# A gated decoder block on eight cores: convolution taps on GpSimd instead of TensorE, recurrence output with tokens on partitions, its norm's sum on VectorE

## Chip, cores and metric

One Trainium2 chip, all 8 cores, one program; core i takes half of one sequence of a batch of four (2,048 tokens each), with no exchange between cores. The metric is the device time in microseconds of the slowest core; lower is better.

## What is computed

```
h = rmsnorm(x, norm_mix_g)
q, f, i, g, c, b, xb, gate_a, gate_b = split(h @ w_in)      # 7 of 512 columns, 2 of 1024
# branch a: gated linear recurrence, 4 heads of 128
q = silu(q) * 128**-0.5 ; f = lb + (1 - lb) * sigmoid(f)
S_t = diag(f_t) S_(t-1) + (1 - f_t) i_t^T ; o_t = S_t^T q_t    # computed chunk by chunk
y_a = (rmsnorm_per_head(o, hg_norm_g) * silu(g)) @ w_branch_a
# branch b: short convolution, 3 taps per channel, causal
u = c * xb ; y = sum_k conv_w[k] * u[t - 2 + k]
y_b = (b * y) @ w_branch_b
x = x + (sigmoid(gate_a) * y_a + sigmoid(gate_b) * y_b) @ w_out
x = x + (silu(h2 @ w_gate) * (h2 @ w_up)) @ w_down            # h2 = rmsnorm(x, norm_ffn_g)
out = rmsnorm(x, norm_final_g)
```

D_MODEL is 1024, the feed-forward width 2816. Matmuls are in bfloat16 with float32 sums.

## The kernel before

The 2,048 tokens are four blocks of 512 (T), each block four chunks of 128 (CH). Weights stand in slabs of 128 x 4096 in a ring of eight places; SWDGE transfers on GpSimd's queue bring them (`load_next`, L630), and a place is filled again once `release` names it. Activations are mostly kept channels-on-partitions: `mm_fm` (L732 to L738) computes 128 channels x 512 tokens in 8 matmuls with the weight tile stationary and the normed input `hT` moving; `mm_tok` (L741 to L748) computes 128 tokens x 512 channels with `hT` stationary and the slab moving.

The order of work. First come `norm_gen` (tokens are loaded, normed, transposed by `transp`), and the passes `pf_gen`, `pv_gen`, `pt_gen`, which run the gate and the state over the previous half of the sequence. The convolution of blocks 0, 1 and 2 (`conv_gen`, L942) is put among them: block 0 beside a norm, then `pf_gen(3)`, then blocks 1 and 2 one behind the other. Then for each block: `dense_gen` (gates, values, q, g, `khat`), `core_gen` (the chunkwise recurrence) and, ahead of the next block's `dense_gen`, `onorm_gen` (the norm of the recurrence's output). The convolution of block 3 is merged with `core_gen(0)`; the half-merged gates `gates_gen(b-1, 0)` are merged with `core_gen(b)`. Behind that come the second half of the gates, the output projection (`d_gen`), and the feed-forward part.

`conv_gen` computes for each of four channel groups m the products c and xb and writes `u` (one buffer for all blocks, with two halo columns); then for each m the product b (8 matmuls), a ScalarE copy of it, three matmuls against diagonal 128x128 matrices `diagw` (built in `late_consts`, L706) on shifted `u` (L970), and a VectorE product into `yb_`.

`core_gen`'s `om` (L1113 to L1129) sums v and AT, and Sb and qin, into one bank with value channels on partitions, squares it on ScalarE and multiplies it with the norm's gain and `gsil` (L727 by `stt`). `onorm_gen` (L1145) sums the squares over partitions with a float32 matmul against ones for each chunk (L1149), takes Ln and Exp over all 512 columns on ScalarE, and multiplies into `og_`.

The order on each engine isn't the order in the source. A planner (`Prog.schedule`) places every operation by a price (`dur`), by its dependences, and by the PSUM banks: TensorE's product takes a bank when it is placed, all eight banks are shared, and one that isn't the oldest open TensorE operation is placed only if two banks stay free. Priorities follow the source's order, over a window of 48 available operations. It adds 0.06 us behind an operation for a successor on the same engine and 0.15 us for one on another. At run time each engine goes through its list in order and waits on semaphores, so an engine that reaches an operation whose input is late holds up everything behind it. The helpers give every operation the helper's line: L715 is any ScalarE activation, L719 `tensor_tensor`, L723 `tensor_scalar`, L727 `scalar_tensor_tensor`, L737 and L746 the matmuls of `mm_fm` and `mm_tok`, L764 the norm's transposes.

Of the kernel before, what the change touches and what calls it, by code (L numbers as in the profile page):

```python
# [397 lines left out]
def build_nc():  # L398
# [11 lines left out]
    with ExitStack() as st:  # L410
# [286 lines left out]
        def late_consts():  # L697
            P.op("dve", lambda E: E.tensor_copy(out=cmask[:], in_=mskf), reads=[b_mskf], writes=[b_cmask])
            P.op("dve", lambda E: E.memset(ones_f[:], 1.0), writes=[b_ones])
# [5 lines left out]
            for k in range(12):  # L705
                P.op("dve", lambda E, k=k: E.tensor_scalar(out=diagw[:, k, :], in0=ident[:], scalar1=cst[:, CW + k:CW + k + 1],  # L706
                                                           scalar2=0.0, op0=ALU.mult, op1=ALU.add),
                     reads=[b_ident, b_cst], writes=[b_diagw])

# [723 lines left out]
```

How the kernel before makes its waits and increments, by code:

```python
        def run(E, e):  # L300
            known = {}
            own = "P_" + e
            for i in self.order[e]:
                o = ops[i]
                need = {}
                for d in list(o.deps) + o.extra:
                    k, v = val[d]
                    if need.get(k, 0) < v:
                        need[k] = v
                for k, v in need.items():
                    if k == own and e == "pe":
                        continue
                    if known.get(k, 0) >= v:
                        continue
                    known[k] = v
                    E.wait_ge(self.sems[k], v)
                if o.chan is not None:
                    o.fn(E).then_inc(self.sems[o.chan], 16)
                else:
                    o.fn(E).then_inc(self.sems[own], 1)
            if e == "sp":
                for b in finals:
                    k, v = val[b.w]
                    if known.get(k, 0) < v:
                        known[k] = v
                        E.wait_ge(self.sems[k], v)
```

## Time and profile before

| | us |
|---|---|
| median of 3 runs | 1044.02 (1042.1 to 1044.39) |
| the profiled execution | 1040.56 |
| its span, slowest core (core 5) | 1038.9 |
| spans of the eight cores | 1034.0 to 1038.9 |
| TensorE busy | 1005.8 |
| VectorE busy | 463.7 |
| ScalarE busy | 414.9 |
| GpSimd busy | 23.2 |

The profile is of one execution on its slowest core. A matmul's own duration overlaps the next one's (a 128x512 matmul is shown with 379 ns, while eight of them take 1.73 us of the chain), so the pace is read from the chain of waits and not from the mean. Numbers after a wait name who ended it.

### The profile page before, as it was taken

What the parts mean: (1) busy time and instruction counts of PE and PEld (TensorE: products, weight loads), DVE (VectorE), ACT (ScalarE), POOL (GpSimd) and SP (SyncE); (2) the same over time, 40 slices, a digit from 0 to 9 for tenths busy, and PEclk for the clock granted to TensorE, in tenths of its full rate; (3) what the DMA queues carried; (4) which work ended last, traced back from release to release, by engine and by line L of the source; (5) the groups of instructions that cost most, each with busy time, mean ns of one, the idle gap of its engine ahead of it and who ended that gap; (6) DMA issues with size and microseconds to landing.
All of it is one profiled execution on the core that took longest, in us unless ns stands there. A gap on an engine that the chain in (4) does not pass through costs nothing.

```text
span 1038.9 us, 15069 instructions; the slowest of 8 cores (1034.0 to 1038.9 us)
## 1 busy us (share of the span) xinstructions
PE 1005.8 (97%) x5414; PEld 490.1 (47%) x5414; DVE 463.7 (45%) x651; ACT 414.9 (40%) x706; POOL 23.2 (2%) x49
## 2 busy tenths in 40 slices
PE   4799999999999999999999899999999999999997
PEld 4555545454545454444444444444444444444444
DVE  5777665576667576436564331212121121232223
ACT  3895743768677675233343321111111111111112
POOL 2000000000000000000000000000000000000000
PEclk9999999999999999999999999999999999999999
DMA  9993334033000262542337544020302216222211
GB/s 196 227 225 103 84 62 82 1 60 64 1 1 2 38 99 67 88 115 87 118 122 156 153 97 81 1 41 1 65 17 37 45 17 202 102 106 102 81 61 62
DMA packets 20233, 84.88 MB, mean 82 GB/s; under 512 B 2368, under 2 KB 2368, under 8 KB 16960
## 3 DMA queue, kind: packets, MB, share of 16 engines
q0 software_dynamic: 5904, 33.03, 19.3%
q1 hardware_dynamic: 14112, 50.62, 14.5%
q8 instruction: 45, 0.74, 0.3%
q14 instruction: 28, 0.23, 0.1%
q10 hardware_dynamic: 144, 0.26, 0.1%
HBM read 100.16 MB, written 16.78 MB: 113 GB/s over the span
## 4 chain that ended last, share of the span: by engine, by line
PE 93%; DMA 3%; ACT 2%; issue 1%; DVE 1%; SPq 0%; ACTq 0%; POOL 0%; DVEq 0%; POOLq 0%
PE pf L737 62%; PE pf L1284 15%; PE pf L746 9%; PE pf L764 2%; DMA ring<-x_prev 1%; PE pf L1149 1%; ACT arena L715 1%; DMA ring<-wall 1%; PE pf L970 1%; PE pf L795 1%; DVE arena L864 0%; PE pf L1121 0%; PE pf L830 0%; PE pf L1082 0%; PE pf L1101 0%
## 5 line engine op out<-in xcount | busy, mean ns | idle before, releaser
L737 PE MATMUL pf<-hT,ring 128*128 128x512 bf16 x2688 | 599.2, 379 | 2.3 <-ACT arena L715 1.9
L737 PEld LDWEIGHTS pf<-hT,ring 128*128 128x128 bf16 x2688 | 261.6, 98 | 314.4 <-issue 5.2
L1284 PE MATMUL pf<-ring,arena 128*128 128x512 bf16 (+1 forms) x726 | 152.2, 373 | 0.0
L715 ACT ACTIVATE arena<-pf 128x512 f32<-128x512 f32 (+3 forms) x164 | 99.0, 643 | 97.5 <-PE pf L737 86.1
L715 ACT ACTIVATE rtmp<-pf 128x512 f32<-128x512 f32 (+1 forms) x89 | 52.9, 595 | 186.8 <-PE pf L737 186.8
L1284 PEld LDWEIGHTS pf<-ring,arena 128*128 128x128 bf16 x726 | 71.0, 98 | 81.2
L719 DVE TENSOR_TENSOR arena<-rtmp,pf 128x512 bf16<-128x512 f32 (+1 forms) x69 | 46.9, 679 | 133.0 <-PE pf L737 128.2
L746 PE MATMUL pf<-ring,arena 128*128 128x512 bf16 x384 | 91.1, 384 | 3.7 <-DMA ring<-wall 3.4
L737 PE MATMUL pf<-arena,ring 128*128 128x512 bf16 x320 | 79.8, 379 | 0.9 <-ACT arena L715 0.9
L715 ACT ACTIVATE rtmp<-hT 128x1024 bf16<-128x1024 f32 (+2 forms) x18 | 17.3, 963 | 123.3 <-DVE hT L719 123.3
L719 DVE TENSOR_TENSOR arena<-arena 128x512 bf16<-128x512 f32 (+2 forms) x62 | 55.6, 897 | 23.1 <-ACT arena L715 20.8
L746 PEld LDWEIGHTS pf<-ring,arena 128*128 128x128 bf16 x384 | 37.5, 99 | 47.7 <-issue 6.1
L719 DVE TENSOR_TENSOR hT<-pf,hT 128x512 f32<-128x512 f32 (+1 forms) x33 | 22.3, 675 | 75.2 <-PE pf L1284 75.2
L715 ACT ACT_TABLE_LOAD x36 | 46.2, 1283 | 5.9 <-PE pf L1149 4.1
L727 DVE SCALAR_TENSOR_TENSOR arena<-arena,pf 128x512 f32<-128x512 f32 x44 | 30.1, 686 | 39.8 <-PE pf L737 33.6
L737 PEld LDWEIGHTS pf<-arena,ring 128*128 128x128 bf16 x320 | 30.1, 98 | 33.0 <-issue 1.5
L715 ACT ACTIVATE rtmp<-arena 128x1024 bf16<-128x1024 f32 (+1 forms) x24 | 25.3, 1053 | 45.9 <-DVE arena L727 45.9
L719 DVE TENSOR_TENSOR arena<-Wt,pf 128x512 bf16<-128x512 f32 x22 | 15.1, 688 | 60.0 <-PE pf L737 58.2
L719 DVE TENSOR_TENSOR hT<-pf,cst_sb 128x1024 bf16<-128x1024 bf16 x32 | 38.1, 1217 | 7.5 <-PE pf L764 7.5
L719 DVE TENSOR_TENSOR arena<-U,pf 128x512 bf16<-128x512 f32 x22 | 15.1, 687 | 58.1 <-PE pf L737 58.1
L630 POOL DMA_DIRECT2D ring<-wall x41 | 22.0, 538 | 830.0 <-PE pf L737 554.4
L715 ACT ACTIVATE arena<-ring 128x1024 bf16<-128x1024 f32 x32 | 33.8, 1056 | 15.2 <-PE pf L764 9.2
(96 smaller groups left out, 664.2 us busy)
## 6 DMA issues: line engine op xcount, KB each, us to landing
ring<-wall POOLq DMA_DIRECT2D x25, 1024.0 KB, 11.1
ring<-x_prev SPq DMA_DIRECT2D x16, 512.0 KB, 8.8
ring<-x_main SPq DMA_DIRECT2D x16, 512.0 KB, 4.7
arena<-x_main SPq DMA_DIRECT2D x16, 512.0 KB, 4.5
x1spill<-arena SPq DMA_DIRECT2D x16, 512.0 KB, 2.9
hT<-x1spill SPq DMA_DIRECT2D x16, 512.0 KB, 3.2
out<-hT SPq DMA_DIRECT2D x15, 512.0 KB, 2.6
ring<-wall POOLq DMA_DIRECT2D x6, 512.0 KB, 6.4
```

The costliest lines, as they stand in the source:

```text
L630: P.dma("pool", lambda E, s=s, idx=idx, a=a, z=z: E.dma_start(out=ring[s][:, a:z], in_=w_d[idx][:, a:z]), reads=need(gates[q]) if q < len( ...
L715: P.op("act", lambda E: E.activation(out=rs(out), in_=rs(in_), func=func, **kw), reads=reads, writes=writes, dur=dur, aset=ASET[func] if f ...
L719: P.op("dve", lambda E: E.tensor_tensor(out=rs(out), in0=rs(a), in1=rs(b), op=op), reads=reads, writes=writes, dur=0.17 + width(out, a, b) ...
L727: P.op("dve", lambda E: E.scalar_tensor_tensor(out=rs(out), in0=rs(a), scalar=s, in1=rs(b), op0=op0, op1=op1), reads=reads, writes=writes, ...
L737: last = E.matmul(pb(bk)[:, 0:ncol], lhsT=sl[:, o_:o_ + 128], rhs=rhs[:, c, :], start=(c == 0), stop=(c == kc - 1))
L746: last = E.matmul(pb(bk), lhsT=lhs(c), rhs=rhs_list[c], start=(c == 0), stop=(c == n - 1))
L764: last = E.transpose(out=tbv.res()[:, c * 128:(c + 1) * 128], in_=xs[:, c * 128:(c + 1) * 128], identity=ident[:])
L795: last = E.matmul(pb(bk)[:, c0:c0 + nc_], lhsT=sl[:, o_:o_ + 128], rhs=rhs[:, c, c0:c0 + nc_], start=(c == 0), stop=(c == 7), skip_group_c ...
L970: last = E.matmul(pb(by), lhsT=diagw[:, k * 4 + m, :], rhs=u[:, m, k:k + T], start=(k == 0), stop=(k == 2))
L1149: P.op("pe", lambda E, bk=bk, c=c: E.matmul(pb(bk), lhsT=ones_f[:], rhs=sqs[c][0], start=True, stop=True), reads=[b_ones, sqs[c][1]], writ ...
L1284: last = E.matmul(pb(bk)[:, 0:w], lhsT=act_v(c)[:, n * 128:(n + 1) * 128], rhs=rl[c], start=(c == 0), stop=(c == 21))
```

## The change

`diagw`, `ones_f` and the matmuls with them go. The convolution's taps become three `tensor_scalar` and two `tensor_tensor` operations on GpSimd for each channel group, in float32, and the product b is read straight from PSUM by VectorE. The b matmuls are given the tap sum as a read, though they don't use it. Scratch: the ScalarE copies of c go to a new pair of tiles `cvs`; the tap sums of blocks 0 to 2 go to the four tiles T10 to T13 (two pairs, alternating), those of block 3 to one pair `cv3`. The g slab is laid out for `mm_tok`, so that `gsil` has tokens on partitions; `om` swaps stationary and moving operands; the squares are summed along the free dimension on VectorE into `sso`; Ln and Exp run once on 128x16; the product is transposed back by TensorE, two chunks (eight 128x128 tiles) to a bank, and copied out by ScalarE with the gain as scale.

```diff
-        sp[nm] = [("rhs" if nm == "i" else "fm", "w_in", 0, 8, n * 512, 512, 0)]
+        sp[nm] = [("rhs" if nm in ("i", "g") else "fm", "w_in", 0, 8, n * 512, 512, 0)]
...
+        def pts(out, a, sc, reads, writes):
+            P.op("pool", lambda E: E.tensor_scalar(out=out, in0=a, scalar1=sc, scalar2=0.0, op0=ALU.mult, op1=ALU.add),
+                 reads=reads, writes=writes, dur=0.7)
+
+        def ptt(out, a, b, reads, writes):
+            P.op("pool", lambda E: E.tensor_tensor(out=out, in0=a, in1=b, op=ALU.add), reads=reads, writes=writes, dur=1.3)
...
             for m in range(4):
+                (a, b_a), (q, b_q) = tmps[0], tmps[1]
+                if len(tmps) > 2:
+                    (a, b_a), (q, b_q) = tmps[2 * (m % 2)], tmps[2 * (m % 2) + 1]
+                pts(a, u[:, m, 0:T], cst[:, CW + m:CW + m + 1], [b_u, b_cst], [b_a])
+                pts(q, u[:, m, 1:T + 1], cst[:, CW + 4 + m:CW + 5 + m], [b_u, b_cst], [b_q])
+                ptt(a, a, q, [b_a, b_q], [b_a])
+                pts(q, u[:, m, 2:T + 2], cst[:, CW + 8 + m:CW + 9 + m], [b_u, b_cst], [b_q])
+                ptt(a, a, q, [b_a, b_q], [b_a])
                 bb = F_()
-                mm_fm(bb, sg, b_sg, m, 8, 0, hT, b_h)
-                i = cyc("p1s", singles)
-                actf(single(i), bank(bb), AF.Copy, [bb.buf], [b_T[i]])
+                mm_fm(bb, sg, b_sg, m, 8, 0, hT, list(b_h) + [b_a])
+                tt(yb_[b][0][:, m, :], a, bank(bb), ALU.mult, [b_a, bb.buf], [yb_[b][1]])
                 yield 8 * MMC
-                by = F_()
-
-                def fn(E, m=m, by=by):
-                    last = None
-                    for k in range(3):
-                        last = E.matmul(pb(by), lhsT=diagw[:, k * 4 + m, :], rhs=u[:, m, k:k + T], start=(k == 0), stop=(k == 2))
-                    return last
-                P.op("pe", fn, reads=[b_diagw, b_u], writes=[by.buf], dur=3 * MMC)
-                tt(yb_[b][0][:, m, :], single(i), bank(by), ALU.mult, [b_T[i], by.buf], [yb_[b][1]])
-                yield 3 * MMC
...
-                mm_fm(bg, sg, b_sg, h, 8, 0, hT, b_h)
+                mm_tok(bg, lambda c: hT[:, c, h * 128:(h + 1) * 128], [sg[:, c * 512:(c + 1) * 512] for c in range(8)], b_sg + [b_h[h]])
...
-                        last = E.matmul(pb(BO)[:, hc], lhsT=vv[:, c, hc], rhs=AT[c % 2][:, h, :], start=(h == 0), stop=False,
+                        last = E.matmul(pb(BO)[:, hc], lhsT=AT[c % 2][:, h, :], rhs=vv[:, c, hc], start=(h == 0), stop=False,
                                         skip_group_check=True)
-                        last = E.matmul(pb(BO)[:, hc], lhsT=Sb[c % 2][:, h, :], rhs=qin[:, h, cs], start=False, stop=True,
+                        last = E.matmul(pb(BO)[:, hc], lhsT=qin[:, h, cs], rhs=Sb[c % 2][:, h, :], start=False, stop=True,
                                         skip_group_check=True)
...
-                stt(t1g[c][0].rearrange("p (h j) -> p h j", j=128), bank(BO).rearrange("p (h j) -> p h j", j=128), cst[:, HGN:HGN + 1],
-                    gsil[:, :, cs], [BO.buf, b_cst, b_gsil], [t1g[c][1]])
+                tt(t1g[c][0], bank(BO), gsil[:, c, :], ALU.mult, [BO.buf, b_gsil], [t1g[c][1]])
+                P.op("dve", lambda E: E.tensor_reduce(out=sso[:, c, :], in_=sqs[c][0].rearrange("p (h j) -> p h j", j=128),
+                                                      axis=mybir.AxisListType.X, op=ALU.add),
+                     reads=[sqs[c][1]], writes=[b_sso[c]], dur=0.7)
...
         def onorm_gen(b):
             sqs = sq_tiles(b)
+            actf(sso[:], sso[:], AF.Ln, b_sso + [b_cst], b_sso, scale=1.0 / 128, bias=cst[:, EPS:EPS + 1])
+            actf(sso[:], sso[:], AF.Exp, b_sso, b_sso, scale=-0.5)
+            otk = []
             for c in range(NCH):
-                bk = F_()
-                P.op("pe", lambda E, bk=bk, c=c: E.matmul(pb(bk), lhsT=ones_f[:], rhs=sqs[c][0], start=True, stop=True),
-                     reads=[b_ones, sqs[c][1]], writes=[bk.buf], dur=0.92)
-                actf(sqs[c][0], bank(bk), AF.Ln, [bk.buf, b_cst], [sqs[c][1]], scale=1.0 / 128, bias=cst[:, EPS:EPS + 1])
-                actf(sqs[c][0], sqs[c][0], AF.Exp, [sqs[c][1]], [sqs[c][1]], scale=-0.5)
-                tt(og_[b][0][:, :, c * CH:(c + 1) * CH], t1g[c][0].rearrange("p (h j) -> p h j", j=128),
-                   sqs[c][0].rearrange("p (h j) -> p h j", j=128), ALU.mult, [t1g[c][1], sqs[c][1]], [og_[b][1]])
+                ov = sqs[c][0].bitcast(BF16)[:, 0:512]
+                tt(ov.rearrange("p (h j) -> p h j", j=128), t1g[c][0].rearrange("p (h j) -> p h j", j=128),
+                   sso[:, c, :].rearrange("p (h o) -> p h o", o=1).to_broadcast([128, 4, 128]), ALU.mult,
+                   [t1g[c][1], b_sso[c]], [sqs[c][1]])
+                otk.append(ov)
+                if c % 2 == 1:
+                    tb = F_()
+                    tbv = bank(tb).bitcast(BF16)
+
+                    def tr(E, c=c, tbv=tbv):
...
+                                last = E.transpose(out=tbv.res()[:, n * 128:(n + 1) * 128],
+                                                   in_=otk[c - 1 + q][:, h * 128:(h + 1) * 128], identity=ident[:])
...
+                    P.op("pe", tr, reads=[sqs[c - 1][1], sqs[c][1], b_ident], writes=[tb.buf], dur=0.5)
+                    actf(og_[b][0][:, :, (c - 1) * CH:(c + 1) * CH].rearrange("p h (c t) -> p h c t", t=CH),
+                         tbv.rearrange("p (c h t) -> p h c t", h=4, t=CH), AF.Copy, [tb.buf, b_cst], [og_[b][1]],
+                         scale=cst[:, HGN:HGN + 1])
...
-        merge((conv_gen(1, P1S), 23.4), (norm_gen(hTs[2], mn(2)), 2.5))
+        merge((conv_gen(1, CVS, P1T), 23.4), (norm_gen(hTs[2], mn(2)), 2.5))
...
-                merge((core_gen(0), 4.8), (conv_gen(3, [8, 9]), 23.4))
+                merge((core_gen(0), 4.8), (conv_gen(3, CVS, cv3), 23.4))
```

## Rows read from the trace of the kernel before

**Rows 1.** The page: busy time by engine.
```profile
PE 1005.8 (97%) x5414; PEld 490.1 (47%) x5414; DVE 463.7 (45%) x651; ACT 414.9 (40%) x706; POOL 23.2 (2%) x49
```

**Rows 2.** The page: granted TensorE clock in 40 slices, tenths.
```profile
PEclk9999999999999999999999999999999999999999
```

**Rows 3.** Windows: stretch, then us busy (instructions) by engine, clock, DMA share, GB/s.
```profile
0.00:40.00 40.00, 22.45 (x215) 16.36 (x216) 21.49 (x45) 22.25 (x47) 6.07 (x17) 0.96 0.92 217
...
40.00:145.00 105.00, 98.77 (x731) 55.43 (x729) 76.44 (x95) 72.59 (x141) 1.58 (x3) 1.00 0.55 134
...
133.00:577.00 444.00, 443.37 (x2390) 215.82 (x2391) 258.50 (x368) 235.03 (x360) 9.71 (x18) 1.00 0.33 70
```

**Rows 4.** Chain of waits: start us, length us, what.
```profile
150.23 0.65 PE pf L970 x3
...
235.24 3.43 PE pf L1149 x8
...
469.57 0.89 PE pf L764 x16
...
125.17 3.45 PE pf L746 x16
...
158.45 5.18 PE pf L737 x24
```

**Rows 5.** Groups by line and form: matmuls, count | busy, mean ns | idle before.
```profile
L970 PE MATMUL pf<-arena,diagw 128*128 128x512 bf16 x48 | 13.0, 379 | 0.0
...
L1149 PE MATMUL pf<-arena,ones_f 128*128 128x512 f32 x32 | 14.4, 592 | 0.0
```

**Rows 6.** Groups by line and form: VectorE and ScalarE.
```profile
L719 DVE TENSOR_TENSOR arena<-arena 128x512 bf16<-128x512 f32 x38 | 26.3, 691 | 16.8 <-ACT arena L715 15.0
...
L727 DVE SCALAR_TENSOR_TENSOR arena<-pf,cst_sb,arena 128x512 f32<-128x512 f32 x16 | 11.9, 749 | 12.6 <-ACT arena L715 12.4 <-issue 0.2
...
L715 ACT ACTIVATE arena<-pf,cst_sb 128x512 f32<-128x512 f32 x16 | 10.8, 676 | 0.0
...
L715 ACT ACTIVATE arena<-arena 128x512 f32<-128x512 f32 x16 | 10.1, 632 | 1.5
...
L715 ACT ACTIVATE arena<-pf 128x1024 f32<-128x1024 f32 x16 | 16.3, 1016 | 11.7 <-PE pf L795 6.2 <-PE pf L737 5.3
...
L916 DVE COPY U<-pf 128x512 f32<-128x512 f32 x1 | 0.7, 691 | 0.2 <-PE pf L910 0.2
```

**Rows 7.** Windows: core of block 0, then block 1 (columns as in rows 3).
```profile
214.00:236.00 22.00, 22.00 (x155) 12.11 (x153) 17.71 (x28) 11.48 (x20) 2.11 (x4) 1.00 0.56 92
...
236.00:292.00 56.00, 56.00 (x313) 27.83 (x312) 36.70 (x55) 38.39 (x56) 0.00 (x0) 1.00 0.12 22
```

**Rows 8.** Groups by line and form: GpSimd.
```profile
L630 POOL DMA_DIRECT2D ring<-wall x41 | 22.0, 538 | 830.0 <-PE pf L737 554.4 <-DVE arena L723 78.9 <-PE pf L1082 53.0
...
L669 POOL TENSOR_SCALAR_AFFINE_SELECT U<-U 128x128 f32<-128x128 f32 x1 | 0.3, 304 | 0.0
...
L668 POOL MEMSET U<- 128x128 f32 x1 | 0.2, 204 | 0.4 <-POOLq L399 0.4
...
L399 POOL MEMSET const-float32-0.0<- 128x1 f32 x1 | 0.1, 98 | 0.5 <-issue 0.5
```

**Rows 9.** Timeline: start us, length us, two dependent operations in a row.
```profile
99.19 0.30 ACT L715 ACTIVATE stat<-stat,cst_sb 128x1 f32<-128x1 f32 x1
...
99.58 0.20 ACT L715 ACTIVATE stat<-stat 128x1 f32<-128x1 f32 x1
```

**Rows 10.** Groups by line and form: VectorE operations with two SBUF inputs, and the norm's scaling.
```profile
L723 DVE TENSOR_SCALAR arena<-ring,stat 128x1024 bf16<-128x1024 f32 x32 | 23.6, 749 | 10.2 <-ACT stat L715 10.2
...
L820 DVE TENSOR_TENSOR_SCAN arena<-smask,arena 128x1024 f32<-128x1024 bf16 x8 | 18.3, 2286 | 0.6 <-ACT rtmp L715 0.5
...
L719 DVE TENSOR_TENSOR arena<-arena 128x1024 bf16<-128x1024 f32 x16 | 19.5, 1222 | 5.9 <-ACT arena L715 5.8
...
L719 DVE TENSOR_TENSOR Wt<-U,Gd 128x512 f32<-128x512 f32 x16 | 11.0, 686 | 0.9 <-DVE U L719 0.9
```

More of the change, by code:

```diff
@@ L415, in build_nc @@
         ident = sb("ident", [128, 128], BF16)
-        ones_f = sb("ones_f", [128, 128], F32)
+        sso = sb("sso", [128, NCH, 4], F32)
         cmask = sb("cmask", [128, 128], U8)
         smask = sb("smask", [128, 2 * T], BF16)
-        diagw = sb("diagw", [128, 12, 128], BF16)
+        cvs = sb("cvs", [128, 2, T], F32)
         U = sb("U", [128, 4, 128], F32)
@@ L473, in bufs @@
             return [Buf(f"{pre}{i}") for i in range(n)]
-        b_cst, b_ident, b_ones, b_cmask, b_smask, b_diagw, b_U, b_W, b_sv, b_e1, b_G, b_e2l, b_zcol, b_hcol = (
-            Buf(n) for n in ["cst", "ident", "ones", "cmask", "smask", "diagw", "U", "W", "sv", "e1", "G", "e2l", "zcol", "hcol"])
+        b_cst, b_ident, b_cmask, b_smask, b_U, b_W, b_sv, b_e1, b_G, b_e2l, b_zcol, b_hcol = (
+            Buf(n) for n in ["cst", "ident", "cmask", "smask", "U", "W", "sv", "e1", "G", "e2l", "zcol", "hcol"])
         b_Sb, b_AT, b_stat = bufs("Sb", 2), bufs("AT", 2), bufs("stat", 8)
@@ L704, in late_consts @@
                 P.op("dve", lambda E, i=i: E.memset(AT[i][:], 0.0), writes=[b_AT[i]])
[L705 to L708, printed above, removed]
         ASET = {AF.Exp: 1, AF.Ln: 1, AF.Silu: 2, AF.Tanh: 2}
@@ L919, in build_nc @@
         P1S = [10, 11, 12, 13]
+        P1T = [(single(i), b_T[i]) for i in P1S]
         def halo_gen():
@@ L940, in halo_gen, with conv_gen @@
                ALU.mult, [bx.buf, b_T[i]], [b_u])
-        def conv_gen(b, singles):
+        def pts(out, a, sc, reads, writes):
[3 more added lines that the diff above has]
+            P.op("pool", lambda E: E.tensor_tensor(out=out, in0=a, in1=b, op=ALU.add), reads=reads, writes=writes, dur=1.3)
+        b_cvs = bufs("cvs", 2)
+        CVS = [(cvs[:, i, :], b_cvs[i]) for i in range(2)]
+        cv3 = []
+        for i in range(2):
+            v, bb = area(f"cv3_{i}", O_MG + 2 * 4096 + 2048 * i, 2048, F32)
+            cv3.append((v, bb))
+        def conv_gen(b, singles, tmps):
             sc, b_sc = slab("c")
@@ L951, in conv_gen @@
                 mm_fm(bc, sc, b_sc, m, 8, 0, hT, b_h)
-                i = cyc("p1s", singles)
-                actf(single(i), bank(bc), AF.Copy, [bc.buf], [b_T[i]])
+                cs_, b_cs = cyc("p1s" + str(b), singles)
+                actf(cs_, bank(bc), AF.Copy, [bc.buf], [b_cs])
                 yield 8 * MMC
@@ L1070, in build_nc @@
                 sqx.append((av, ab_))
+        b_sso = bufs("sso", NCH)
         def core_gen(b):
@@ L1146, in onorm_gen @@
             sqs = sq_tiles(b)
+            actf(sso[:], sso[:], AF.Ln, b_sso + [b_cst], b_sso, scale=1.0 / 128, bias=cst[:, EPS:EPS + 1])
+            actf(sso[:], sso[:], AF.Exp, b_sso, b_sso, scale=-0.5)
+            otk = []
             for c in range(NCH):
[L1148 to L1154 removed]
+                ov = sqs[c][0].bitcast(BF16)[:, 0:512]
[7 more added lines that the diff above has]
+                    def tr(E, c=c, tbv=tbv):
+                        last = None
+                        for q in range(2):
+                            for h in range(4):
+                                n = q * 4 + h
+                                last = E.transpose(out=tbv.res()[:, n * 128:(n + 1) * 128],
+                                                   in_=otk[c - 1 + q][:, h * 128:(h + 1) * 128], identity=ident[:])
+                        return last
+                    P.op("pe", tr, reads=[sqs[c - 1][1], sqs[c][1], b_ident], writes=[tb.buf], dur=0.5)
+                    actf(og_[b][0][:, :, (c - 1) * CH:(c + 1) * CH].rearrange("p h (c t) -> p h c t", t=CH),
+                         tbv.rearrange("p (c h t) -> p h c t", h=4, t=CH), AF.Copy, [tb.buf, b_cst], [og_[b][1]],
+                         scale=cst[:, HGN:HGN + 1])
                 yield 0.9
```

10 lines of the change are left out of this document (4 added, 6 removed).

## The prediction

> **What bounds the kernel now.** I read the page's engine line first: TensorE is busy 1005.8 of 1038.9 us, VectorE and ScalarE under half of it, GpSimd 23.2 us, nearly all of it DMA issue [rows 1, 8]. The clock is full in every slice [rows 2], so nothing can be won or lost there that the table of busy time doesn't show. The windows say where TensorE isn't busy: 17.6 us in the first 40 us (transfers), 6.2 us up to 145 us, and 0.6 us in the 444 us between 133 and 577 us [rows 3]. That long stretch holds the convolutions of blocks 1 to 3 and all recurrences, and TensorE alone is the bound in it: work taken from TensorE comes off the span one for one, as long as TensorE finds other work in its list at every moment. A busy TensorE isn't quite TensorE at its peak, so I take the pace from the chain: 24 matmuls of 128x512 in 5.18 us, 0.216 us each [rows 4].
>
> **What leaves TensorE.** The diagonal matmuls: 48 [rows 5], and three take 0.65 us on the chain [rows 4], so 16 x 0.65 = 10.4 us. Four of the groups (2.6 us) stand before 133 us, where 2 or so us of waits already lie; I count them in full, because they stood back to back with other matmuls. The norm's float32 matmuls: eight passes, for one block's four chunks, take 3.43 us on the chain [rows 4]; 32 passes [rows 5] make four blocks, 13.7 us. Added: per block 16 transposes of 128x128, which take 0.89 us on the chain [rows 4], 3.6 us in all. The g matmuls and those of the recurrence's output change places of their operands and not their number or size: 0, since L746, which is in `mm_tok`'s form already, runs 16 matmuls in 3.45 us, the same 0.216 each [rows 4]; I see no reason for either sign. Sum on TensorE: -10.4 - 13.7 + 3.6 = **-20.5 us**.
>
> **What moves on VectorE and ScalarE.** Per block, VectorE loses four `stt` (0.749) for four `tt` from PSUM (0.69), keeps the four products of 0.691, and gains four reductions over 512 columns. The trace has no reduction; a copy of 512 float32 takes 0.691 [rows 6], the bounds are 0.53 (512 of the norm's 0.749 for 1,024, with its fixed part) and 1.14 (half of a scan of 1,024 columns, 2.286) [rows 10], and I take 0.69: +2.6 us. ScalarE loses four Ln (0.676) and four Exp (0.632), gains two copies of 1,024 columns (1.016) [rows 6] and two small ones (0.3 and 0.2) [rows 9]: -2.7 us; it also loses the 16 copies of b. In block 1 of 56 us VectorE has 36.7 and ScalarE 38.4 [rows 7]; after the change it is some 39 and 35 of 53.5. Neither becomes the bound of a block, so I cost both at nothing; their cover is TensorE's gate and value matmuls of the next block (13.8 us), which don't need the norm. The new chain behind the last `om` is long: square 0.7, reduce 0.7, Ln and Exp 0.6, four products 2.8, transposes 0.45, copy 1.0, some 6 to 7 us. Behind blocks 0 to 2 it is hidden by those matmuls; behind block 3 by the gate matmuls of `gates_gen(3, 0)`, of which six groups of 1.73 us need nothing from it. Zero, and at most 3 us if the list puts them badly. The removed `diagw` and `ones_f` builds ran before 11 us, while VectorE waited for transfers: zero.
>
> **What GpSimd gets.** 16 groups (4 blocks x 4) of three `tensor_scalar` and two `tensor_tensor` over 512 columns. No row shows either. For one input the bounds are a memset, 0.204 for 128 columns and 0.098 for one [rows 8], which makes 0.10 + 4 x 0.106 = 0.52 for 512, and the affine select, 0.304 for 128 [rows 8], so 0.10 + 4 x 0.206 = 0.92. For two inputs they are VectorE's 0.69 [rows 6] and twice the affine select, 1.85. A group so costs between 3 x 0.52 + 2 x 0.69 = 2.9 and 3 x 0.92 + 2 x 1.85 = 6.5 us. I take 4.7, the middle. It is also what the planner is told (3 x 0.7 + 2 x 1.3), whose other prices fit the rows (0.70 for the 0.69 of a `tensor_tensor`, 0.216 for a matmul). The five operations hang together and each waits for the one before: two such in a row stand 0.09 us apart [rows 9], so 5 x 0.09 makes a chain of 5.1 us, against 5.0 in the plan. A block's taps take 20 us, all of them behind the last product of `u`.
>
> The Trainium skill (GPSIMD Engine Reference, section 3.1) gives 4497 ns for an addition of 2,048 float32 columns there, half the speed of VectorE; a quarter of it is 1.12 us for one addition here, inside my bounds, and no trace here shows it.
>
> **The new wait.** Every b matmul (1.73 us) now waits for its tap sum, on the in-order list of TensorE, with everything behind it. The planner knows this and puts other work ahead. Blocks 0 and 3 have `pf_gen(3)` and `dense_gen(1)` for that. The tight place is between blocks 1 and 2: there is one `u`, so block 2's products wait until block 1's taps are read, 20 us. In these TensorE has three b groups (5.2), and of block 2's c and xb groups six or seven (10.4 to 12.1): xb results stay in PSUM until `u` is free, the previous half's sum holds another bank, and two banks must stay free. With some transposes (1 to 2) that makes 17 to 19 of 20 us. I take **+1.5 us** of planned gap (0 to 4 over all four blocks; block 3 with its single pair of tiles runs taps, matmul and product in series, 5.0 + 1.7 + 0.7 + gaps = 7.9 us a group, but `dense_gen(1)` has 27 us of work). DMA issues share GpSimd's queue: seven fall between 139 and 236 us, 0.54 us each [rows 8]; those for q and g are wanted some 15 us after they can start, so a group's length of delay (5 us) costs nothing.
>
> What the plan doesn't know is the real length of each chain, and TensorE pays for overruns. The planner doesn't price any clash of GpSimd with VectorE; the trace of before has next to no GpSimd work at such times, so its cost lies between 0 and all that VectorE does with two SBUF inputs or the norm's scaling during the chains. Blocks 0 and 1: four scalings each, 4 x 0.75 = 3.0 us. Block 2, beside `dense_gen(0)`: two scans of 2.29 and four products of 1.22, 9.5 us. Block 3: that of `dense_gen(1)` 9.5, and eight of 0.69 (state, norm) 5.5, 15 us [rows 10]. All of it on the path would be 30.5 us. I take **+7 us**: a fifth to a quarter.
>
> For that the Trainium skill has a rule that speaks against this change: the two engines share a pair of SBUF ports as an exclusive lock, and a VectorE instruction with two SBUF inputs, or a scaling in its two-port mode, and a GpSimd one that reads SBUF block each other for the whole instruction (SBUF — State Buffer, "Who interferes with whom"). No run here shows it yet; my sum stands without it, the rule as it stands is the third rival.
>
> Total: -20.5 + 1.5 + 7 = -12.0 us, so 1040.56 becomes 1028.6. The profiled execution lies 3.5 us under the median of the runs, 1044.02; against that the forecast is **1032.0 us**.
>
> **The rivals.**
> 1. *All of it is hidden.* Taps take the plan's time or less and TensorE loses under 2 us: 1044.0 - 20.5 + 1 = 1024.5. For it: TensorE's transposes are planned at 0.7 and take 0.45, and there is work to spare after 185 us. Against it: the list is in order. Chance 0.22.
> 2. *Forecast*, stalls of 3 to 13 us, 1026.5 to 1036.5. Chance 0.42.
> 3. *Mutual blocking.* A GpSimd operation that starts while VectorE is in such an instruction waits for half of it on average. Per chain 20 starts; blocks 0 and 1: share 3/20, wait 0.37, 1.1 us each; block 2: share 0.47, mean length 1.58, 7.4 us; block 3, over 31.5 us: share 0.48, mean length 1.08, 5.2 us. Together 14.8; all on TensorE's path: -20.5 + 1.5 + 14.8 = -4.2, 1040. It is what the skill's rule named above would do. VectorE is blocked too, and in the core of block 0 it is busy 17.7 of 22 us [rows 7], where it has least to give. Chance 0.18 for 1036.5 to 1042.
> 4. *GpSimd is slow.* If a group costs the upper 6.5 + 0.45 = 6.95 us, TensorE reaches each b matmul 1.95 us early against the plan, 16 x 1.95 = 31 us: -20.5 + 1.5 + 31 = +12, **1056**. It stands in the four convolution stretches, 100 to 262 us, and decides from (20.5 - 1.5) / 16 = 1.2 us over the plan per group, 6.2 us. For it: the affine select is the only row in which GpSimd reads an input. Chance 0.14.
> 5. *The change doesn't do what it says*: part of the removed matmuls wasn't on the path (2.6 us before 133 us, where ScalarE is busy seven tenths of the time from 40 to 145 us [rows 3]), or the new order starves a core stage by as much as it saves. Around 1044. Chance 0.04.
>
> **The numbers.** About 0.2% (2.1 us) is what a measurement here can tell from no change. Faster: rivals 1 and 3, the forecast, less a little of 3's edge, 0.81; same 0.04; slower 0.15, rival 4 and a part of 5. The range takes in the forecast, rival 1 nearly whole and rival 3: 1021 to 1044, with about 0.16 above and 0.04 below.
>
> **What the profile after would show.** No L970 or L1149 matmuls; TensorE busy some 985 us. GpSimd with 80 more operations, about 80 us busy, some 0.7 and 1.3 us each. Waits of TensorE's L737 on GpSimd, a few us in all, each under 3 us, between 100 and 260 us; from 300 us on, blocks of 53.7 us instead of 56.25. If the waits on GpSimd pass 19 us, rival 4 is right; if VectorE's two-input products get longer than their 0.69 and 1.22 us, and only where GpSimd works, rival 3. If the blocks after 300 us don't shorten, the norm was not TensorE's cost. I would be wrong altogether if TensorE waited on ScalarE or VectorE in the core stages.

## The result, and the profile after

The change brought 1036.3 us (median of 5 runs, 1035.9 to 1039.1) against a median of 1044.4; the ratio, taken over the fast runs alone since one run of the kernel before fell in a slower state of the chip (1146.7 us), is 0.9944, 95% interval 0.9929 to 0.9959. That is 0.56% faster, 5.9 us, where 12 were forecast. Measured a second time (e15, beside e13, e14 and e16), it gave 0.9926 (0.9908 to 0.9944), 7.7 us. The gain is 6 to 8 us, and no better known.

The profiled execution took 1036.3 us too, its slowest core (core 7) 1034.7. The page of the kernel after, then the same windows as in [rows 3] and a split of the stretch in which the convolutions lie (columns as there):

```profile
PE 991.8 (96%) x5398; PEld 484.6 (47%) x5398; DVE 478.1 (46%) x654; ACT 398.4 (38%) x674; POOL 112.0 (11%) x129
...
POOL 2000707817200000000000000000000000000000
```

```profile
133.00:577.00 444.00, 433.71 (x2426) 212.27 (x2424) 281.11 (x392) 227.40 (x338) 77.98 (x78) 1.00 0.32 71
...
60.00:145.00 85.00, 80.15 (x552) 41.54 (x551) 59.69 (x74) 54.40 (x108) 20.73 (x21) 1.00 0.42 125
145.00:300.00 155.00, 144.82 (x858) 72.02 (x856) 110.33 (x147) 85.64 (x129) 71.96 (x67) 1.00 0.23 42
300.00:560.00 260.00, 259.88 (x1430) 126.86 (x1429) 159.63 (x232) 131.92 (x196) 6.02 (x11) 1.00 0.34 83
```

Two of these against the same windows of the kernel before:

```profile
60.00:145.00 85.00, 81.14 (x570) 42.59 (x569) 59.85 (x75) 55.83 (x112) 0.91 (x2) 1.00 0.45 115
145.00:300.00 155.00, 155.00 (x876) 77.04 (x874) 94.14 (x135) 95.94 (x146) 3.17 (x6) 1.00 0.22 38
```

From 145 to 300 us TensorE was never idle and now is for 10.2 us; from 60 to 145 us the loss is 1.0 us; behind 300 us nothing. It lies in the part of the span in which GpSimd's digits stand. What TensorE waits for there (waits from 60 to 560 us: total, times, longest):

```profile
PE pf L731 <- POOL arena L942: 4.1, 3, 2.0
PE pf L731 <- POOL rtmp L942: 3.9, 5, 1.4
PE pf L887 <- DVE hT L713: 1.7, 1, 1.7
PE pf L740 <- DVE hT L713: 1.1, 2, 0.5
PE pf L758 <- DVE arena L717: 1.0, 1, 1.0
```

8.0 us of it is the new wait for the tap sums (L942, blocks 0 to 2 in rtmp, block 3 in the arena), the rest a scatter of waits, mostly for VectorE, of which the kernel before had 0.6 us. VectorE in turn now waits for GpSimd: before each next block it copies the last two columns of the one `u` to its front (L957), and stands until the taps have been read.

```profile
DVE arena L957 <- POOL rtmp L938: 4.9, 2, 4.4
```
 GpSimd's operations themselves, by line and form:

```profile
L942 POOL TENSOR_TENSOR rtmp<-rtmp 128x512 f32<-128x512 f32 x24 | 31.9, 1336 | 1.5 <-POOL rtmp L938 0.5
L938 POOL TENSOR_SCALAR rtmp<-arena,cst_sb 128x512 f32<-128x512 bf16 x36 | 30.9, 869 | 57.2 <-DVE arena L713 56.2 <-POOL rtmp L942 0.9
...
L938 POOL TENSOR_SCALAR arena<-arena,cst_sb 128x512 f32<-128x512 bf16 x12 | 14.4, 1198 | 7.0 <-DVE arena L713 3.8 <-PE pf L1175 2.0 <-POOL arena L942 1.2
L942 POOL TENSOR_TENSOR arena<-arena 128x512 f32<-128x512 f32 x8 | 11.5, 1438 | 1.5 <-POOL arena L938 0.5
```

The 80 operations take 88.7 us. In the timeline some stand by themselves at 0.69 (`tensor_scalar`, at 122.7 us) and 1.26 us (`tensor_tensor`); 48 x 0.69 + 32 x 1.26 would be 73.4. So 15.3 us, nearly one for each of the 16 groups, are over the undisturbed time, and I read them as clashes with VectorE, in which one engine holds up the other over SBUF. Spans on GpSimd are rough, but the other side shows the same. In the timeline around 110 us, and then around 191 us:

```profile
109.92 1.81 DVE L717 TENSOR_SCALAR arena<-ring,stat 128x1024 bf16<-128x1024 f32 x1
109.92 1.26 POOL L942 TENSOR_TENSOR rtmp<-rtmp 128x512 f32<-128x512 f32 x1
...
191.24 2.29 DVE L814 TENSOR_TENSOR_SCAN arena<-smask,arena 128x1024 f32<-128x1024 bf16 x1 [1.01 <-ACT arena L709]
...
191.52 2.51 POOL L938 TENSOR_SCALAR rtmp<-arena,cst_sb 128x512 f32<-128x512 bf16 x1 [0.17 <-POOL rtmp L942]
```

VectorE's scaling, 0.75 us when alone [rows 10], and GpSimd's addition start together; the addition takes its 1.26 and the scaling 1.81 us, that is some 1.1 us of standing still. At 191 us it is the other way round: VectorE's scan starts first and takes its 2.29 us, and GpSimd's 0.69 us operation ends 0.5 us behind it, after 2.51. From 100 to 300 us these VectorE groups are

```profile
L717 DVE TENSOR_SCALAR arena<-ring,stat 128x1024 bf16<-128x1024 f32 x12 | 13.0, 1098 | 2.3 <-ACT stat L709 2.3
...
L814 DVE TENSOR_TENSOR_SCAN arena<-smask,arena 128x1024 f32<-128x1024 bf16 x4 | 9.1, 2287 | 1.3 <-ACT arena L709 1.0 <-ACT rtmp L709 0.3
...
L713 DVE TENSOR_TENSOR arena<-arena 128x1024 f32<-128x1024 f32 x4 | 6.2, 1551 | 0.2
```

1.10 us where [rows 10] had 0.75, 1.55 where the two-input product took 1.22; the scan kept its 2.29. The Trainium skill says in SBUF — State Buffer, "Who interferes with whom", that the two lock each other out for whole instructions, and who is first wins. The trace agrees, with 1.81 for 0.75 us in the one direction and 2.51 for 0.69 in the other.

The norm's part, in the groups and in the chain of waits (start, length):

```profile
L1137 DVE TENSOR_REDUCE sso<-arena 128x4 f32<-128x512 f32 x16 | 10.8, 675 | 0.0
...
L1175 PE MATMUL pf<-ident,arena 128*128 128x128 bf16 x64 | 4.4, 219 | 0.3 <-DVE arena L713 0.3
```

```profile
303.16 0.89 PE pf L1175 x16
304.06 6.91 PE pf L740 x32
...
358.04 6.91 PE pf L740 x32
```

The reduction takes 0.675 us, the 16 transposes 0.89 us, and a block 358.04 - 304.06 = 54.0 us, where 53.7 were forecast and the kernel before took 56.2 (301.83 to 358.07 in its chain).

### The profile page after: what moved, and what is told of

Read it like the earlier page. It is cut to its first block, busy times and chain, and to the rows that moved or that the text cites. A ratio compares the mean times of both kernels' runs of the same rounds, so it can differ in the third digit from the quotient of the medians.

```text
span 1034.7 us, 15063 instructions; the slowest of 8 cores (1026.8 to 1034.7 us)
## 1 busy us (share of the span) xinstructions
PE 991.8 (96%) x5398; PEld 484.6 (47%) x5398; DVE 478.1 (46%) x654; ACT 398.4 (38%) x674; POOL 112.0 (11%) x129
## 4 chain that ended last, share of the span: by engine, by line
PE 83%; DMA 5%; issue 4%; POOL 4%; DVE 3%; ACT 1%; SPq 0%; POOLq 0%; DVEq 0%; ACTq 0%
PE pf L731 55%; PE pf L1311 15%; PE pf L740 9%; DMA arena<-x_main 2%; DMA ring<-x_prev 1%; PE pf L758 1%; DMA ring<-wall 1%; POOL rtmp L942 1%; DVE arena L713 1%; POOL arena L938 1%; POOL arena L942 1%; PE pf L789 1%; ACT arena L709 1%; POOL rtmp L938 1%; DVE arena L858 0%
## 5 line engine op out<-in xcount | busy, mean ns | idle before, releaser
L731 PE MATMUL pf<-hT,ring 128*128 128x512 bf16 x2560 | 571.4, 379 | 8.5 <-POOL arena L942 4.1
L731 PEld LDWEIGHTS pf<-hT,ring 128*128 128x128 bf16 x2560 | 248.5, 98 | 306.1 <-issue 13.4
L709 ACT ACTIVATE arena<-pf 128x512 f32<-128x512 f32 (+3 forms) x156 | 94.5, 642 | 103.4 <-PE pf L731 83.3
L713 DVE TENSOR_TENSOR arena<-rtmp,pf 128x512 bf16<-128x512 f32 (+1 forms) x57 | 38.6, 677 | 126.9 <-PE pf L731 125.2
L709 ACT ACTIVATE rtmp<-pf 128x512 f32<-128x512 f32 (+1 forms) x65 | 38.5, 592 | 138.2 <-PE pf L731 138.2
L740 PE MATMUL pf<-ring,hT 128*128 128x512 bf16 x256 | 59.0, 379 | 0.5 <-DVE hT L713 0.5
L713 DVE TENSOR_TENSOR arena<-arena 128x512 bf16<-128x512 f32 (+2 forms) x46 | 46.6, 1014 | 3.8 <-ACT arena L709 1.3
```

What stands on the lines that cost most here:

```text
L709: P.op("act", lambda E: E.activation(out=rs(out), in_=rs(in_), func=func, **kw), reads=reads, writes=writes, dur=dur, aset=ASET[func] if f ...
L713: P.op("dve", lambda E: E.tensor_tensor(out=rs(out), in0=rs(a), in1=rs(b), op=op), reads=reads, writes=writes, dur=0.17 + width(out, a, b) ...
L731: last = E.matmul(pb(bk)[:, 0:ncol], lhsT=sl[:, o_:o_ + 128], rhs=rhs[:, c, :], start=(c == 0), stop=(c == kc - 1))
L740: last = E.matmul(pb(bk), lhsT=lhs(c), rhs=rhs_list[c], start=(c == 0), stop=(c == n - 1))
```

## The experiments

The ratios below are to the kernel before on the same chip. The runs stand on four chips (e1 to e4; e5 to e8; e9 to e12; e13 to e16), whose medians for the kernel before lie between 1043.0 and 1045.8 us, so compare by ratios. Line numbers differ by a few from kernel to kernel. A dot line in a cut of code stands for lines left out.

**e1 and e2: each part by itself.** e1 keeps `conv_gen` and `diagw` of before, e2 keeps `om`, `onorm_gen` and the g slab of before.

```diff
 # e1
-        merge((conv_gen(1, CVS, P1T), 23.4), (norm_gen(hTs[2], mn(2)), 2.5))
+        merge((conv_gen(1, P1S), 23.4), (norm_gen(hTs[2], mn(2)), 2.5))
...
 # e2
-        sp[nm] = [("rhs" if nm in ("i", "g") else "fm", "w_in", 0, 8, n * 512, 512, 0)]
+        sp[nm] = [("rhs" if nm == "i" else "fm", "w_in", 0, 8, n * 512, 512, 0)]
...
```

> The recurrence's output and its norm as in the change, the convolution's taps on TensorE as before. My theory: the norm's part gives its whole -10.1 us (13.7 off, 3.6 on) and the taps' part is worth nothing or costs something, so 1034.3, ratio 0.990 to before, and faster than the whole change. Rival: the loss lies in the norm's part (its longer chain, VectorE and ScalarE), then this gives under 5 us, 1040 or more.

> The taps on GpSimd as in the change, the output and its norm as before. My theory: -10.4 us of matmuls and +13.8 us of lost time between 57 and 302 us, so about 1047 to 1048, slower than before by 0.3%. Rival (the loss lies in the norm's part): 1034 to 1036.

e1: 1035.1 us, ratio 0.9914 (0.9899 to 0.9928). e2: 1046.3 us, ratio 1.003 (1.0017 to 1.0042). The norm's part gives 9.0 of its 10.1 us; the taps cost 3.1 us although they take 10.4 us of matmuls away. The two add up to -5.9 us, the change as first measured. The window from 145 to 300 us, e1 and then e2:

```profile
145.00:300.00 155.00, 154.87 (x912) 77.87 (x911) 98.46 (x146) 92.90 (x140) 3.17 (x6) 1.00 0.22 41
```

```profile
145.00:300.00 155.00, 145.39 (x834) 71.63 (x833) 105.09 (x138) 86.85 (x130) 72.13 (x67) 1.00 0.23 42
```

Of the change's 10.2 us of idle TensorE in this window, e2 has 9.6 and e1 0.1: they come with the taps.

**e3: no wait of TensorE for the sums.**

```diff
-                mm_fm(bb, sg, b_sg, m, 8, 0, hT, list(b_h) + [b_a])
+                mm_fm(bb, sg, b_sg, m, 8, 0, hT, b_h)
```

> The change without the tap sum among the reads of the b matmuls: TensorE never waits for GpSimd itself, the product in PSUM does. If the wait on the in-order list is the cost, 4 to 8 us come back, 1029 to 1032. Rival: the banks then fill up and TensorE waits for a bank in place of the tap sum, so within 2 us of the change.

1045.9 us, ratio 1.0017 (1.0004 to 1.003): 8 us worse than the change, and worse than the rival's figure too. TensorE's largest waits from 60 to 300 us are now for VectorE:

```profile
PE pf L887 <- DVE arena L713: 6.4, 2, 5.3
PE pf L731 <- DVE arena L713: 4.5, 4, 1.5
PE pf L824 <- DVE arena L713: 2.7, 2, 1.4
PE pf L758 <- DVE arena L713: 2.4, 1, 2.4
```

The product of b waits in its bank for a sum that isn't there, VectorE stands at that product with everything behind it (17.9 us for `rtmp` and 8.0 for the arena from 60 to 300 us, all for GpSimd's L942), and transposes and others wait for VectorE. Part of the loss is clock as well: from 60 to 145 us the granted clock is 0.94 on all eight cores, where the change has 1.00.

```profile
60.00:145.00 85.00, 73.87 (x507) 38.26 (x505) 55.75 (x69) 51.89 (x100) 18.77 (x21) 0.94 0.36 101
```

The read that looks needless holds the matmul back until VectorE can take its result.

**e4, e5 and e6: taps out, taps beside, taps that hold u.**

```diff
 # e4
-                pts(a, u[:, m, 0:T], cst[:, CW + m:CW + m + 1], [b_u, b_cst], [b_a])
...
-                tt(yb_[b][0][:, m, :], a, bank(bb), ALU.mult, [b_a, bb.buf], [yb_[b][1]])
+                tt(yb_[b][0][:, m, :], u[:, m, 2:T + 2], bank(bb), ALU.mult, [b_u, bb.buf], [yb_[b][1]])
 # e5, on top of e4
+                pts(a, smask[:, 0:T], cst[:, CW + m:CW + m + 1], [b_smask, b_cst, b_ut[b]], [b_a])
...
 # e6, on top of e4
+                pts(a, u[:, m, 0:T], cst[:, CW + m:CW + m + 1], [b_u, b_cst, b_ut[b]], [b_a])
...
```

> The change with the five GpSimd operations of each group left out; the product b is multiplied by u itself, so the taps are left out of the result. If GpSimd's chain is the whole loss, this gives all of -20.5 us: 1023 to 1025. Rival: the new order loses time by itself (fewer matmuls to cover ScalarE and VectorE up to 300 us), then it stays above 1029.

> As e4 (the taps are left out of the result), but GpSimd does the same 80 operations beside, from the same moments on, on a tile that nothing else writes and into tiles that nobody reads: no buffer of u is held and nobody waits for GpSimd, only the clash of GpSimd and VectorE over SBUF is left. If the clash by itself is the loss, 1032 to 1038. If the loss is the chain that others wait for, no more than 2 us above e4, 1025 to 1027: I expect this one.

> As e5, but GpSimd reads u itself, so the next block's products wait until its taps are read; still nobody waits for the sums. If the single u is the largest part of the loss, most of the 11 us between e4 and the change come back here: 1031 to 1034. If it is the wait for the sums, within 2 us of e5.

| | us | ratio (95%) |
|---|---|---|
| e4, no taps | 1024.8 | 0.9821 (0.9807 to 0.9836) |
| e5, the same work beside, nobody waits | 1031.7 | 0.9893 (0.9872 to 0.9915) |
| e6, as e5, reading u | 1036.5 | 0.994 (0.9924 to 0.9956) |
| the change | 1036.3 | 0.9944 (0.9929 to 0.9959) |

In e5 and e6 the copies of c also lie in other tiles, and all sums go to one pair of tiles.

e4 gives 18.7 us of my 20.5, so the removal was priced nearly right and the order without the taps loses nearly nothing. e5 went against what I expected: the same operations, waited for by nobody, cost 0.7%, 7 us. They slow VectorE (the 512-column scan L859 from 1.27 to 1.95 us, the 1024-column one from 2.29 to 2.45, from 100 to 300 us).

```profile
L815 DVE TENSOR_TENSOR_SCAN arena<-smask,arena 128x1024 f32<-128x1024 bf16 x5 | 12.3, 2450 | 1.7 <-ACT rtmp L710 1.1 <-ACT arena L710 0.6
L718 DVE TENSOR_SCALAR arena<-ring,stat 128x1024 bf16<-128x1024 f32 x12 | 10.7, 910 | 1.1 <-ACT stat L710 1.1
L859 DVE TENSOR_TENSOR_SCAN arena<-arena,zcol 128x512 f32<-128x512 f32 x4 | 7.7, 1953 | 0.0
```

Part of the 7 us is clock. The window from 60 to 145 us has a granted clock of 0.96 on all eight cores of e5, 1.00 in e4 and in the change:

```profile
60.00:145.00 85.00, 78.44 (x542) 40.59 (x540) 63.66 (x72) 53.85 (x108) 23.10 (x22) 0.96 0.38 109
...
134.00:142.00 8.00, 7.78 (x27) 2.89 (x26) 2.96 (x5) 2.45 (x5) 0.00 (x0) 0.65 0.38 134
```

Just ahead of the slow stretch TensorE had stood still twice, for 2.63 and 1.10 us, both times for VectorE (timeline; the number in brackets is the idle time before). The first wait is for a scaling behind two of the slowed scans:

```profile
126.36 3.88 DVE L859 TENSOR_TENSOR_SCAN arena<-arena,zcol 128x512 f32<-128x512 f32 x2
...
131.14 0.61 PE L759 MATMUL pf<-ident,arena 128*128 128x128 bf16 x8 [2.63 <-DVE arena L718]
...
133.30 1.01 PE L888 MATMUL pf<-ident,arena 128*128 128x128 bf16 x8 [1.10 <-DVE hT L714]
134.53 7.83 PE L732 MATMUL pf<-hT,ring 128*128 128x512 bf16 x24 [0.23 <-DVE hT L714]
```

The clock then fell from 2.4 to 1.2 GHz for part of the 24 matmuls that follow; they take 7.83 us in the chain where [rows 4] had 5.18, which is 2.6 us.

e6, which holds u besides, is slower by another 0.5%, outside both figures that I gave for it. It comes out at the change's time, but not by the change's losses: nobody in e6 waits for a sum, and it has the 0.96 window of e5 on most cores, which the change hasn't. So e5 and e6 show that GpSimd's work costs time even where no one waits for its result, by way of VectorE and the clock. They don't split the 11 us between e4 and the change into clash, buffer and waits. Each of these kernels also has its own order from the planner.

**e7, e9, e10, e13, e14: only the planner's prices.** The program is the change's; the two `dur` of GpSimd's operations differ, and with them the order.

```diff
-                 reads=reads, writes=writes, dur=0.7)
+                 reads=reads, writes=writes, dur=0.95)
...
-            P.op("pool", lambda E: E.tensor_tensor(out=out, in0=a, in1=b, op=ALU.add), reads=reads, writes=writes, dur=1.3)
+            P.op("pool", lambda E: E.tensor_tensor(out=out, in0=a, in1=b, op=ALU.add), reads=reads, writes=writes, dur=1.36)
```

> The change with the planner's prices of the two GpSimd operations set to what the profile of the change shows, 0.95 and 1.36 us in place of 0.7 and 1.3, so a group of 5.9 us in the plan. If the loss comes from an order planned with chains that are too short, 3 us or more come back, 1033 or less. If TensorE has no other work in those stretches, the waits only move: within 2 us of the change. I expect the second.

> The change with the planner's prices of the GpSimd operations at what they take undisturbed in the profile, 0.69 and 1.26 us. If the gain of e7 (8 us) is that of an honest price, this is as the change or worse, 1035 to 1039. If the planner's order is a matter of luck at the scale of 8 us, anything from 1028 to 1044 can come.

> The same with 1.2 and 1.45 us, over what the profile shows on average (0.8 to 1.2, and 1.35), so a group of 6.8 us in the plan. If it is the in-order wait on late sums that costs, this stays near e7, 1027 to 1032, with nearly no wait of TensorE on GpSimd, and may lose a little where the plan leaves a gap. If e7 was luck, 1034 or more.

> The change with prices of 0.85 and 1.36 us, between those of the change (0.7, 1.3) and of e7 (0.95, 1.36): a group of 5.3 us in the plan against 5.9 measured. If the time follows the price's distance from the measured chain, this lies between: ratio to before 0.988 to 0.993. If the order is luck, it is anywhere from 0.985 to 0.997.

> The change with 1.05 and 1.40 us, between e7 and e10 (0.992): a group of 6.3 us in the plan. If the time follows the distance, 0.987 to 0.991; if luck, anywhere from 0.985 to 0.997.

| | prices | us | ratio (95%) | TensorE idle, 145 to 300 us |
|---|---|---|---|---|
| e9 | 0.69, 1.26 | 1040.4 | 0.9952 (0.9934 to 0.9971) | 10.8 |
| the change | 0.70, 1.30 | 1036.3 | 0.9944 (0.9929 to 0.9959) | 10.2 |
| e13 | 0.85, 1.36 | 1027.8 | 0.9844 (0.9829 to 0.9859) | 3.4 |
| e7 | 0.95, 1.36 | 1028.5 | 0.9864 (0.9848 to 0.988) | 4.4 |
| e14 | 1.05, 1.40 | 1028.9 | 0.9856 (0.9839 to 0.9874) | 4.5 |
| e10 | 1.20, 1.45 | 1036.3 | 0.9919 (0.9899 to 0.9938) | 10.2 |

The last column is of the slowest core. In e7 and e10 that core's trace lacks some 15 matmul records in the window; their cores with all records show about 3.3 and 8.5 us.

My theory that TensorE had no other work in those stretches is dead: the same operations, in an order planned for chains of 5.6 to 6.3 us a group (the prices, and five gaps of 0.06), are 6 to 9 us faster than in one planned for 5.0 (by the ratios, against e15). In e13 the window and the waits from 60 to 300 us are

```profile
145.00:300.00 155.00, 151.60 (x899) 76.11 (x898) 111.84 (x154) 96.42 (x135) 66.69 (x66) 1.00 0.24 40
```

```profile
PE pf L887 <- DVE hT L713: 1.7, 1, 1.7
PE pf L740 <- DVE hT L713: 1.1, 2, 0.5
...
PE pf L731 <- POOL rtmp L942: 0.3, 1, 0.3
```

One wait of 0.3 us on GpSimd is left of the 8.0. In blocks 0 to 2 (`rtmp`), where 3.9 us of those waits lay, the GpSimd operations are as slow as in the change (`tensor_scalar` 0.864 against 0.869 us, x36; `tensor_tensor` 1.349 against 1.336), so there it is the order alone that made the waits go. In block 3 (the arena), where the other 4.1 us lay, the new order also meets fewer clashes: 0.925 against 1.198 us (x12), and 1.266 against 1.438 for the additions.

```profile
L938 POOL TENSOR_SCALAR rtmp<-arena,cst_sb 128x512 f32<-128x512 bf16 x36 | 30.8, 864 | 59.0 <-DVE arena L713 52.8 <-PE pf L758 5.5 <-POOL rtmp L942 0.7
...
L938 POOL TENSOR_SCALAR arena<-arena,cst_sb 128x512 f32<-128x512 bf16 x12 | 11.1, 925 | 8.4 <-DVE arena L713 7.1 <-POOL arena L942 1.2
```

With prices above the real ones the gain goes again: e10's TensorE waits for VectorE (3.2 us) and still for GpSimd (4.5 us in two waits). Why a longer plan makes waits isn't settled. The time isn't smooth in the price: three runs stand together, with two worse ones below and one above. My figures for the distance between price and measured chain failed three times out of four: e10 was to stay at 1027 to 1032 us, e14's ratio was to be 0.987 or more, and e13's 0.9844 is better than even the range that I gave for luck; only e9 did as it said, a little slower than the range. So it is shown that the order from these two prices is worth 8 us, but not that an honest price gives the best order.

**e12: the clash taken off VectorE.** e7, with eight of the norm's scalings on ScalarE:

```diff
+                if n >= 24:
+                    actf(xs1[j], xt1[k], AF.Copy, [b_xt1[k], b_stat[s]], [b_xs1[j]], scale=stat[:, s, 1:2])
+                else:
...
```

> e7, with the scaling of the normed tokens of blocks 2 and 3 (8 operations of 0.75 us) on ScalarE, so that it can't clash with GpSimd in the convolutions of blocks 1 and 2. The change showed them at 1.10 us on average. If the clash still costs on TensorE's path after the order is mended, 1 to 3 us under e7; if it is covered, within 1 us of e7 or above it, since ScalarE takes 1.06 us for each.

1035.7 us, ratio 0.9907 (0.9888 to 0.9925): 4 us worse than e7. Inconclusive for the clash, since the order changed with the engines and brought waits of its own (the window from 145 to 300 us has 6.9 us of idle TensorE, and a granted clock of 0.98).

**e8, e11 and e16: the taps on VectorE**, one `tensor_scalar` and two `scalar_tensor_tensor` for each group; e11 without the added read.

```diff
-                pts(a, u[:, m, 0:T], cst[:, CW + m:CW + m + 1], [b_u, b_cst], [b_a])
...
+                ts(a, u[:, m, 0:T], cst[:, CW + m:CW + m + 1], 0.0, [b_u, b_cst], [b_a])
+                stt(a, u[:, m, 1:T + 1], cst[:, CW + 4 + m:CW + 5 + m], a, [b_u, b_cst, b_a], [b_a], op1=ALU.add)
+                stt(a, u[:, m, 2:T + 2], cst[:, CW + 8 + m:CW + 9 + m], a, [b_u, b_cst, b_a], [b_a], op1=ALU.add)
```

> The change with the taps on VectorE: one tensor_scalar and two scalar_tensor_tensor for each group, about 0.5 + 2 x 0.7 = 1.9 us, so the chain of a block is under 8 us and not 20 and nothing clashes. If the length of the chain is what costs, 1025 to 1030, faster than the change and than the norm's part alone. Rival: VectorE, busy 281 of 444 us between 133 and 577 us, gets 30 us more in 190 and becomes the one that TensorE waits for: 1034 or more.

> e8 (taps on VectorE) without the tap sum among the reads of the b matmuls. In e8 TensorE waited 6.8 us for VectorE's taps, in two waits. If that order is the cost, 1027 to 1030; if the banks then fill up as in e3, 1034 or more.

> The change unaltered, on the same chip as the other runs of this call, for their ratios: 0.993 to 0.996 as measured.

> e11 (taps on VectorE, no added read) on the same chip as the change: a ratio of 0.984 to 0.987 if the 1 per cent between them isn't that of another chip.

e8: 1033.4, ratio 0.991 (0.9894 to 0.9926), between my figure and the rival's. e11: 1030.1, 0.9854 (0.9835 to 0.9872); e16: 1028.5, 0.9846 (0.9827 to 0.9865), beside e15, the change itself, at 1036.8 and 0.9926. Here the same edit as e3 helps where it hurt there. Part of e8's loss is clock: from 145 to 300 us its granted clock is 0.98 on all cores, and 0.96 to 1.00 from 60 to 145 us, where e16 has 1.00. The tap operations of e8:

```profile
L721 DVE SCALAR_TENSOR_TENSOR rtmp<-arena,cst_sb,rtmp 128x512 f32<-128x512 bf16 x24 | 16.9, 744 | 0.1
...
L717 DVE TENSOR_SCALAR rtmp<-arena,cst_sb 128x512 f32<-128x512 bf16 x12 | 5.4, 481 | 0.2
```

A group takes 0.48 + 2 x 0.74 = 2.0 us there, a third of GpSimd's 6. In e16 VectorE is busy 121 of the 155 us from 145 to 300 (110 in the change) and TensorE idle for 2.3 us of them:

```profile
145.00:300.00 155.00, 152.74 (x895) 76.56 (x893) 121.32 (x186) 92.76 (x133) 3.60 (x6) 1.00 0.25 42
```

The two best versions, e13 and e16, were measured on one chip at 0.9844 and 0.9846: the same. Both beat the change (e15) by 0.8% and the kernel before by 1.5%.

## Why the prediction was wrong

**What leaves TensorE, -20.5 us: nearly right.** e4 brings 18.7 us, and e1 9.0 of the norm's 10.1. The pieces fit: transposes 0.89 us a block, blocks of 54.0 us where 53.7 were forecast.

**VectorE's and ScalarE's part at nothing: right behind 300 us.** The reduction was taken at 0.69 and is 0.675 (the sum that I gave as +2.6 us for VectorE should read +2.5), and behind 300 us nothing waits (259.88 of 260 us busy). Ahead of 300 us VectorE isn't free of cost, but by the clashes and not by the norm.

**GpSimd's prices: right when alone.** 3 x 0.69 + 2 x 1.26 = 4.6 us for a group, 4.7 taken.

**The step that failed is the size of the stalls**, "+1.5 us" of planned gap and "+7 us: a fifth to a quarter" of the clash, 8.5 us in all. The runs showed 13.8 in their place. From the first use of the state's matmul (53.9 and 57.8 us) to the values of block 2 (301.83 and 304.06, both in the chains) the kernel took 247.9 us before and 246.3 after, so 1.7 us came out of the 10.4 + 2 x 2.54 = 15.5 expected up to there: 13.8 us were lost. 8.0 are waits on the sums, 3.2 other idle time. The remaining 2.6 don't show as idle, probably because a matmul's drawn end runs past the next one's start (1.89 us drawn for eight that take 1.73 of the chain, at each of some 20 waits); that is an estimate. -20.5 + 13.8 = -6.7, between the 5.9 and the 7.7 us that were measured. The rest of the profile's difference (1040.56 to 1036.3, only 4.3) is that the slowest core of the profile after reaches its first state matmul at 57.8 us; the seven others do at 51.3 to 54.6, near the 51.3 to 54.0 of before.

The +7 had no reason behind its share. I had taken 30.5 us as all that VectorE could do to the chains and put "a fifth to a quarter" of it on the path, while rival 3, worked out from starts and shares, gave 14.8 us. The measured excess on GpSimd is 15.3, a chain of (88.7 / 16) + 0.45 = 6.0 us a group against 5.0 in the plan. That the total fits so well is partly luck: rival 3 had 1.1, 1.1, 7.4 and 5.2 us for blocks 0 to 3, and their operations took 2.1, 1.7, 4.4 and 7.5 us more than 0.69 and 1.26 us each.

**What the forecast had the wrong way round** is where the clash does its harm. I had it as overrun of a chain that TensorE pays for one for one, hence as a property of GpSimd's speed. e7 and e13 show that TensorE can be given other work for all but 0.3 us of those waits, in blocks 0 to 2 with the operations as slow as ever. The loss of 8 us came through the order. That the plan's price was the middle of my bounds and fitted the undisturbed operation made me trust it; what it lacked was the clash, which I had worked out two paragraphs later and not carried back to the plan.

Two things the forecast didn't look at. "Nothing can be won or lost" at the clock held for the change, but e3, e5, e6 and e8 lost time there, with granted clocks of 0.94 to 0.98 in a stretch. And the one `u` holds up VectorE too, 4.9 us at L957; by itself that is no measure of the loss, since e13 waits there for 8.4 us and is 8 us faster:

```profile
DVE arena L957 <- POOL rtmp L938: 8.4, 2, 4.6
```

**The rivals.** Rival 4, GpSimd slower than planned by 1.2 us a group, was near in its price: it was 1.0 slower, yet TensorE lost less than that 16 times over, probably because planned slack took some (no run shows that apart). Rival 3 had the mechanism and the size of the excess; its -4.2 us lies nearer to the measured 5.9 to 7.7 us of gain than my -12, though the median of 1036.3 us is just inside the band of the forecast, at its upper edge of 1036.5. Rival 1 was what e7 and e13 came near to. The place, 100 to 262 us and nothing behind 300, was right. Of the signs to look for, the waits on GpSimd came to 8.0 us, more than "a few us in all", though each was at most 2.0, and the two-input product went from 1.22 to 1.55 us, the sign of rival 3; TensorE was busy 991.8 us where I had some 985.

**Open**: why e10's dearer prices lose again, how much of e5's 7 us is the clash and how much the order that the planner happened to give, and how the change's 13.8 us split between clash, the one `u` and the planned order.

## What to carry to other kernels

Where an order is planned ahead, moving work to another engine is only as good as the order that the plan gives it. Read the duration in company, clashes included, from a first profile and plan again, with more than one price: here two numbers were worth 0.8%, the best order wasn't the one with the dearest price, and a price above the measured one lost the gain. Try the two parts of a change apart before believing a sum: one gave all of the gain and the other took a third of it back. When work that nobody waits for costs time, look at what it does to its neighbour and to the granted clock. And of two engines for an off-path job, the one whose chain is short (2 us against 6) did as well as the idle one, though it was far busier.
